# Squares of the later norms summed in pairs on GpSimd; table copies and in-chunk matrices re-ordered

## The edit

Norms 1 to 4 (all but the last block of the last norm) get a step on GpSimd: each odd squared tile is added to the even one before it, in place, and the stat waits for it and sums the four even tiles only. The table copies of layer 0 are put behind the last block of SSM rows on the queue, as four transfers in place of eight (the halves of `PHS` are swapped so that a table is copied whole). `KM` moves to other memory and is asked for earlier, within the convolution projection of layer 0 and after the SSM rows of layer 1; the second convolution block's result, the projected pooling weights and half of the gate tiles move to make room, and the second convolution block waits for two sets of staged rows to have left their buffer.

```diff
--- before.py
+++ after.py
@@ -180,8 +180,6 @@
                 yield whats
                 if i == 8 and pt < 3:
                     put("st1", l, pt + 1)
-                    if pt == 2:
-                        put("km_in", l)
                     state["sums"] = pt + 2
                 if i > 3:
                     step(state["rots"])
@@ -238,12 +236,12 @@
             step(ra)
             step(g0, 2)
             drain(ra)
-            want_tabs(l)
             step(g0, 2)
             ub = block("u", l, 3)
             step(ub, 2)
             step(g0, 2)
             drain(ub)
+            want_tabs(l)
             step(g0, 2)
             put("uc_pad", l)
             sc = None
@@ -270,6 +268,8 @@
                     for what in hc:
                         put(*what)
                     hc.clear()
+                if k == 9:
+                    put("km_in", l)
             for whats in blocks("p", l, (2, 3)):
                 for what in whats:
                     put(*what)
@@ -515,7 +516,7 @@
     UC = at("uc", [16, 2, 258], BF16, o_rd)
     PO = at("po", [4, NB, 512], BF16, o_rd)
     ACTB = at("actb", [NB, 8, 512], BF16, o_ra)
-    CV = [at("cv%d" % i, [4, 512], F32, o) for i, o in enumerate((o_rb, o_rb + 8192, o_x, o_x + 8192))]
+    CV = [at("cv%d" % i, [4, 512], F32, o) for i, o in enumerate((o_rb, o_x + 32768, o_x, o_x + 8192))]
     WC = at("wc", [16, 2, 9, 16], BF16, o_rc)
     W1 = at("w1", [16, 2, 128], BF16, o_rc + 9216)
     ZT = at("zt", [8, 128], BF16, o_rc)
@@ -527,8 +528,8 @@
     GR = at("gr", [32, 256], BF16, o_x)
     TAB = [at("tab%d" % i, [2, 4, 256], F32, o_x + 16384 + 8192 * i) for i in range(2)]
     YB = at("yb", [4, 2048], BF16, o_x + 16384)
-    KM = at("km", [8, 4, 128], BF16, o_rc + 9216)
-    WPR = at("wpr", [4, 1024], BF16, o_x + 32768)
+    KM = at("km", [8, 4, 128], BF16, o_rb + 8192)
+    WPR = at("wpr", [4, 1024], BF16, o_rb + 8192)
     TG = [at("tg%d" % i, [512], F32, o_x + 40960 + 2048 * i) for i in range(3)]
     LT = [at("lt0", [2, 512], F32, o_x + 40960), at("lt1", [2, 512], F32, o_x + 47104)]
     WGRF = at("wgrf", [4, 128], F32, o_x + 45056)
@@ -540,7 +541,7 @@
     EDGE = at("edge", [4, 4, 2, 2], F32, o_x + 63488 + 1792)
     assert NPT * 64 <= 1792
     ACC = [at("acc%d" % i, [3, 512], F32, o_x + 8192 * i) for i in range(2)]
-    GT = [at("gt%d" % i, [512], F32, o_rb + 2048 * i) for i in range(8)]
+    GT = [at("gt%d" % i, [512], F32, (o_x + 24576 if i > 3 else o_rb) + 2048 * i) for i in range(8)]
 
     ACCE = [at("acce%d" % i, [3, 512], F32, o_rc + 8192 * i) for i in range(2)]
 
@@ -596,6 +597,10 @@
     def col(i):
         return COLS[:, i:i + 1]
 
+    def paired(n, b):
+
+        return n > 0 and (n, b) != (4, 3)
+
     def norm_gain(n):
 
         return NL * LC if n == 4 else n // 2 * LC + 8 * (n % 2)
@@ -655,7 +660,7 @@
             sl = slice(2 * (hq % 2), 2 * (hq % 2) + 2)
             return TAB[hq // 2 % 2][:, 1, sl], TAB[hq // 2 % 2][:, 0, sl]
         n = hq % 3 if l else hq
-        return PHS[l][n][:, 0], PHS[l][n][:, 1]
+        return PHS[l][n][:, 1 - l], PHS[l][n][:, l]
 
     css = [l * LC + 64 for l in range(NL)]
     are, aim, ldt = ([COLS[:, css[l] + 16 * i:css[l] + 16 * i + 16] for l in range(NL)] for i in range(3))
@@ -734,9 +739,8 @@
                 e.wait_ge(V.sem, V.at("apply", 0, 1))
                 e.wait_ge(A.sem, A.at("turn_s", l, 2 * pt + 1))
                 for i in range(2):
-                    for k in range(2):
-                        to = TAB[pt][:, k, 2 * i:2 * i + 2]
-                        e.dma_start(out=to, in_=PHS[0][2 * pt + i][:, 1 - k]).then_inc(t.sem, t.tick(l, pt))
+                    to = TAB[pt][:, :, 2 * i:2 * i + 2]
+                    e.dma_start(out=to, in_=PHS[0][2 * pt + i][:, :]).then_inc(t.sem, t.tick(l, pt))
                 return
             if pt > 1:
                 e.wait_ge(V.sem, V.at("scan", l, pt - 2, 11))
@@ -760,7 +764,8 @@
 
         def km_in(l):
             t = ds("km")
-            e.wait_ge(P.sem, P.at("st1", l, 3))
+            e.wait_ge(V.sem, V.at("apply", 2 * l, 3))
+            e.wait_ge(P.sem, P.at("in_mats", l, 3, 1))
             e.wait_ge(ds("k_out").sem, ds("k_out").at(l))
             e.dma_start(out=KM[:, :], in_=s_k[:, :]).then_inc(t.sem, t.tick(l))
 
@@ -848,6 +853,12 @@
             for i in range(0, 8, 2):
                 e.dma_start(out=s_k[:, i:i + 2].rearrange("p i j t -> p (i j) t"), in_=ZT[:, :]).then_inc(t.sem, t.tick())
 
+        def square(n, b, kt):
+            if paired(n, b) and kt % 2:
+                e.wait_ge(A.sem, A.at("square", n, b, kt))
+                e.tensor_tensor(out=SQ[:, kt - 1], in0=SQ[:, kt - 1], in1=SQ[:, kt], op=ALU.add
+                                ).then_inc(G.sem, G.tick("pair", n, b))
+
         def load(n, key):
             t = ds("slot%d" % (n % NSLOT))
             e.wait_ge(P.sem, P.at(*key))
@@ -878,7 +889,7 @@
                 e.wait_ge(V.sem, V.at("k0", 0, 1))
             e.memset(HC[:, :, :, 0:4], 0.0).then_inc(G.sem, G.tick("hc_pad", l))
 
-        parts = dict(begin=begin, k_zero=k_zero, x_first=x_first, load=load, pt_in=pt_in, uc_pad=uc_pad, hc_pad=hc_pad)
+        parts = dict(begin=begin, k_zero=k_zero, x_first=x_first, square=square, load=load, pt_in=pt_in, uc_pad=uc_pad, hc_pad=hc_pad)
         for what, *at in order:
             if what in parts:
                 parts[what](*at)
@@ -919,7 +930,9 @@
             if n == 0 and b == 0:
                 e.wait_ge(V.sem, V.at("ones"))
             e.wait_ge(A.sem, A.at("square", n, b, 7))
-            chain(ps[:, i], [(ONESB[:, :], SQ[:, kt]) for kt in range(KT)]).then_inc(P.sem, P.tick("stat", n, b))
+            if paired(n, b):
+                e.wait_ge(G.sem, G.at("pair", n, b))
+            chain(ps[:, i], [(ONESB[:, :], SQ[:, kt]) for kt in range(0, KT, 2 if paired(n, b) else 1)]).then_inc(P.sem, P.tick("stat", n, b))
 
         def proj(key, n, m, b, h_of=None, slot_new=False):
             i = oldest()
@@ -1342,6 +1355,9 @@
             if m == 0:
                 if b == 0:
                     e.wait_ge(ds("k_out").sem, ds("k_out").at(l))
+                if b == 1:
+                    e.wait_ge(ds("stg2").sem, ds("stg2").at("c", l, 2))
+                    e.wait_ge(ds("stg3").sem, ds("stg3").at("p", l, 3))
                 for pt in (2 * b - 4, 2 * b - 3):
                     if b > 1:
                         e.wait_ge(ds("g_out%d" % pt).sem, ds("g_out%d" % pt).at(l))
```

## What the kernel has to compute

```python
def rms_norm(x, g):
    y = x * lax.rsqrt(jnp.mean(x * x, axis=-1, keepdims=True) + EPS)
    return y * g

h = rms_norm(x, norm1)                 # x: (2048, 1024) on each core
z = h @ w_in                           # 5120 columns, split into u_a, v_b, u_c, gates
y_a = s5_mixer(u_a, ...) @ ssm_w_proj  # 32 groups of 16 channels, 64 complex states each
y_b = conv_module(v_b, ...)            # GLU, 31 taps, layer norm, silu, projection
y_c = pool_mixer(u_c, ...)             # windows 2, 4, 8, 16
merged = gates[:, :, 0] * y_a + gates[:, :, 1] * y_b + gates[:, :, 2] * y_c
x = x + merged @ w_out
h = rms_norm(x, norm2)
x = x + (silu(h @ w_gate) * (h @ w_up)) @ w_down
# after both layers: rms_norm(x, final_norm)
```

## Where the time went without the edit

| | |
|---|---|
| time, median of 3 | 2056.85 us (2055.16 to 2387.34) |
| profiled execution: its time; span of the slowest core | 2053.78 us; 2051.9 us |
| spans of the 8 cores; granted clock | 2044.4 to 2051.9 us; 0.985 to 0.987 |
| TensorE busy (matmul) | 1946.4 us, 95% |
| VectorE, ScalarE, GpSimd busy | 988.8 us (48%), 630.2 us (31%), 84.9 us (4%) |
| chain that ended last | TensorE 89%, ScalarE 3%, VectorE 2% |
| summing matmuls of the norms | 160, with 31.1 us idle before them |
| one square on ScalarE, 128x512 | 624 ns |
| one update of `x` on VectorE, 128x512 | 686 ns |
| scan arithmetic on VectorE, 128x1024 | 1214 to 1220 ns |

### Profiler output for the unedited kernel

The page is one execution under the profiler, slowest core; times in us unless marked ns, Lnnn a source line. Parts: engine busy times, 40 slices in busy tenths (PEclk is TensorE's granted clock), DMA queues, the critical chain, the costliest instruction groups (busy, mean ns, idle before and its releaser), DMA issues.

```text
span 2051.9 us, 29007 instructions; the slowest of 8 cores (2044.4 to 2051.9 us)
## 1 busy us (share of the span) xinstructions
PE 1946.4 (95%) x10372; PEld 893.2 (44%) x10544; DVE 988.8 (48%) x1437; ACT 630.2 (31%) x1040; POOL 84.9 (4%) x166
## 2 busy tenths in 40 slices
PE   4699999999999999999999979999999999999996
PEld 1245444444444444444444434444444444444443
DVE  6779664444545444422444876444446223233235
ACT  6424762222332103121332258222224110101123
POOL 1001000000000000000000000000000000000000
PEclk9899999999999999999999989999999999999998
DMA  9638741221441133242384864212242220413104
GB/s 234 138 70 158 142 99 21 42 42 21 143 73 31 31 52 74 52 83 33 102 196 92 166 145 82 73 21 42 42 144 42 42 42 7 66 31 52 31 11 164
DMA packets 80171, 160.52 MB, mean 78 GB/s; under 512 B 17696, under 2 KB 50848, under 8 KB 77216
## 3 DMA queue, kind: packets, MB, share of 16 engines
q0 software_dynamic: 22352, 80.19, 23.5%
q1 hardware_dynamic: 55120, 77.41, 12.7%
q10 hardware_dynamic: 2560, 1.05, 0.3%
HBM read 195.68 MB, written 27.39 MB: 109 GB/s over the span
## 4 chain that ended last, share of the span: by engine, by line
PE 89%; ACT 3%; DVE 2%; issue 2%; SPq 2%; DMA 1%; ACTq 1%; DVEq 0%
PE ps L911 85%; PE ps L1068 2%; SPq L697 1%; PE ps L1048 1%; DMA km<-k_mid 1%; ACTq L1297 1%; DVE tmp L1433 1%; ACT sq L1268 1%; DVE tmp L1657 0%; PE ps L1015 0%; PE ps L1019 0%; DMA ud<-stg 0%; PE ps L995 0%; SPq L710 0%; SPq L739 0%
## 5 line engine op out<-in xcount | busy, mean ns | idle before, releaser
L911 PE MATMUL ps<-h,slot 128*128 128x512 bf16 x5255 | 1194.0, 380 | 18.5 <-DVE h L1436 6.9
L911 PEld LDWEIGHTS ps<-h,slot 128*128 128x128 bf16 x5376 | 525.8, 98 | 649.3 <-issue 23.8
L1433 DVE TENSOR_TENSOR actb<-ps,sgf 128x512 bf16<-128x512 f32 x176 | 121.5, 691 | 416.6 <-PE ps L911 396.6
L911 PE MATMUL ps<-actb,slot 128*128 128x512 bf16 x1379 | 304.2, 379 | 1.5
L1415 ACT ACTIVATE sgf<-ps 128x512 f32<-128x512 f32 x176 | 105.0, 597 | 630.3 <-PE ps L911 623.8
L1436 DVE SCALAR_TENSOR_TENSOR acc<-gt,ps 128x512 f32<-128x512 f32 x180 | 123.4, 687 | 238.2 <-PE ps L911 236.4
L1408 ACT ACTIVATE gt<-ps,hb 128x512 f32<-128x512 f32 x192 | 131.0, 687 | 332.8 <-PE ps L911 332.7
L911 PEld LDWEIGHTS ps<-actb,slot 128*128 128x128 bf16 x1408 | 137.8, 98 | 166.1
L1433 DVE TENSOR_TENSOR x<-ps,x 128x512 f32<-128x512 f32 x192 | 130.2, 689 | 134.1 <-PE ps L911 134.1
L854 POOL DMA_DIRECT2D slot<-wts x144 | 76.0, 530 | 1757.8 <-PE ps L911 1589.8
L1268 ACT ACTIVATE sq<-x 128x512 bf16<-128x512 f32 x160 | 94.5, 624 | 116.1 <-DVE x L1436 60.4
(11 more groups left out here) (137 smaller groups left out, 1004.9 us busy)
## 6 DMA issues: line engine op xcount, KB each, us to landing
slot<-wts POOLq DMA_DIRECT2D x150, 512.0 KB, 6.2
x<-xT SPq DMA_DIRECT2D x16, 512.0 KB, 17.1
x<-xT SPq DMA_DIRECT2D x4, 2048.0 KB, 16.4
x_mid<-x SPq DMA_DIRECT2D x4, 2048.0 KB, 8.5
x<-x_mid SPq DMA_DIRECT2D x4, 2048.0 KB, 17.2
outT<-x SPq DMA_DIRECT2D x4, 2048.0 KB, 6.7
uc<-stg SPq DMA_DIRECT2D x64, 64.0 KB, 6.3
hc<-stg SPq DMA_DIRECT2D x32, 128.0 KB, 2.8
```

Of the source, the lines that this page charges most:

```text
L911: ins = e.matmul(out, lhsT=a, rhs=b, start=k == 0, stop=k == len(pairs) - 1)
L1433: return e.tensor_tensor(out=out, in0=a, in1=b, op=op)
```

## On the chip

The edit hardly moved the run time (-0.35%).

The changed kernel takes 2048.24 us (median of 9) beside 2055.04 us for the kernel before on the same chips; the ratio is 0.9965 with an interval of 0.9953 to 0.9976, so it is about 7 us faster (4.9 to 9.7). The forecast was 25 us.

What follows compares the result with a forecast made beforehand. TensorE, busy 95% of the span at the upper clock level, was taken to bound the kernel. Gains of 13 + 4 + 8 = 25 us gave a forecast of 2031 us, range 2021 to 2043.

Steps and rivals of the forecast that it cites:

- The sums: Sums of squares on TensorE: fifteen of twenty norm blocks drop four matmuls each, 60 × 0.216 = 13 us.
- 1.85 us of slack: Before a block's stat: 3.46 us of two chains less about 1.6 us; an add of 1.0 to 1.5 should fit.
- The last SSM rows first: TensorE's 12.83 us wait for the last SSM rows: they gain about 5.6 us, counted as 4 us with later tables.
- what was foreseen: Layer 0's tables land later, and the scan and the in-chunk matrices behind it need them; net gain counted 4 us.
- The in-chunk matrices: Layer 1's wait for km, 9.54 us, goes, with its clock dip; the last tile's matmuls wait a little: 8 us.
- hidden by free banks: The second convolution block's new wait for its rows should be hidden by free banks; no cost counted.
- The way to no gain: Adds over 3 us or slowed beside VectorE delay every stat, waits drop TensorE's clock, tables land late: 2058 us.

## Afterwards

### Why the prediction was wrong

The time fell by 7 us, not by 25. Two things took most of the rest: the last add of a block came too late for its stat, in the second block of all four norms and the fourth of two, and moving a buffer to make room for the early matrices gave ScalarE a wait that cost layer 0 some 6 us.

- **The sums, forecast at 13 us.** That was 60 matmuls at 0.216 us, and the last add of a block was thought to fit into 1.85 us of slack before its stat. The matmuls were counted rightly, and the add was sized rightly (1.19 us). The step that failed is the slack, built up from the durations of one tile and taken for every stat. It was 1.76 us at the third stat of a norm but 0.99 at the second: ScalarE loads a table of 1.28 us before the first block's scale, VectorE starts that block's apply as much later, then makes six updates of `x` in a row, and the last square is late by that backlog. Into 0.99 us went the add with its hand-over, 1.29 us, and 0.90 by which the apply grew: 1.20 too much, and TensorE waited 1.17. (That the table load is what makes this stat tight is read from the trace; no run leaves it out.)
- **What the sums gave.** From the first to the fourth stat the four norms took 46.61, 50.07, 46.62 and 45.00 us on core 0 before and 46.69, 48.86, 46.50 and 43.78 us after, 2.5 us less in all. With 0.86 us for each of the three paired fourth stats that makes 5 us. With this part of the change alone the kernel gained 6.8 us (4.3 to 9.1). With the last add left out of the whole change, though TensorE then sums five tiles and not four, the waits were gone, the four stretches took 44.83, 48.28, 44.83 and 43.20 us, and the kernel was 13.8 us (9.7 to 17.9) faster than before.
- **Two smaller shares of that loss.** The first add runs beside the apply and stretches it from 5.39 to 6.29 us; without that add the wait before the second stat fell from 1.17 to 0.28 us. At the fourth stat of norms 1 and 3 GpSimd also issues weight loads, 0.57 us each, between the adds, and TensorE waited 0.91 us there. Without the first add that wait went too, so how much of it is the loads' is open.
- **The last SSM rows first, forecast at 4 us.** Right in its way, and low: alone 6.0 us (ratio 0.9971, 0.9956 to 0.9985). The rows were to gain 5.6 us, and on core 4 their issue did end 5.4 us earlier (99.13 before, 93.76 after). But TensorE could start 1.7 us after that end, where it had been 6.6, so it started 9.0 us earlier in the median of the cores; why the last rows land so much sooner is not shown. The later tables cost what was foreseen, a wait of 0.65 to 3.65 us, by core, for the matrices behind the scan.
- **The in-chunk matrices, forecast at 8 us.** Layer 1 did gain, 5.2 us over the median of the cores; 8 was read from core 4, whose wait of 9.54 us was longer than the 6.26 us of core 0. What failed is the sentence that the second convolution block's new wait would be hidden by free banks. That wait is for pooling rows whose last transfers were issued at about 190 us and landed at 203 on core 2. ScalarE idled 13.28 us for them, the banks stayed full, and `st2` needs just those banks. This part of the change alone left the time unchanged (1.0002, 0.9992 to 1.0012): layer 0's GLU matmuls, which take the SSM's output, began 6.0 us later and layer 1 was 5.2 us shorter. With the buffer put elsewhere and the wait gone, all else as changed, the kernel took 2040.22 us beside 2056.85, a gain of 13.8 us (9.7 to 17.7) and about twice that of the change as made. A kernel with both mended, this wait and the last add, was not run.
- **The sum.** 5 us of the norms, 6.2 of the rows and 5.2 of layer 1, less 6.0 for the new wait, are 10.4 us, by core 0 and by medians of the cores. The 6.0 is itself uncertain within the whole change: against the kernel without the wait, layer 0's GLU began some 2.5 us later on cores 0 to 3 of the changed kernel, and some 7 us later on the eight cores of the kernel with the last add left out. The 7 measured (4.9 to 9.7) are the slowest core's, and which core that is varies from run to run; the difference isn't settled further.
- **The way to no gain** that I named was adds of over 3 us, or adds slowed beside VectorE, with waits that drop TensorE's clock. The add took 1.35 us beside the apply, and the greater loss was VectorE's own, 0.90 us. Behind the wait of 1.17 us the granted clock stayed at its upper level, 2.4 GHz (1.00 from 549.8 to 564.0 us on core 0).

### What to carry to other kernels

Slack before a step is read from when its inputs are done in the trace, at each place where the step stands (here the last square, 0.99 us ahead at one stat and 1.76 at the next), not built up from the durations of one item, because an in-order engine may be working off a backlog. When work moves to an idle engine, look whether the next step waits for its last piece, and leave that piece out of the move: with three adds of four the kernel gained 13.8 us, with four 7. When a buffer is moved to let something start early, list what its new neighbours wait for, and follow the engine that takes over that wait to the banks it holds.

### What the runs showed of the hardware

GpSimd's add and VectorE's apply slow each other. Alone the add takes 1.16 us, beside the apply 1.35, and the eight operations of the apply, which read two tiles of SBUF, take 6.29 us for 5.39. The updates, with one input in PSUM, kept their pace with adds beside the later ones: 7 in 4.26 us, against 6 in 3.67 without. The Trainium skill (GPSIMD Engine Reference, Specifications) says that GpSimd shares its SBUF interfaces with VectorE, with contention when a VectorE instruction has two SBUF inputs; the trace agrees, with 0.90 us lost to one add.

The Trainium skill (GPSIMD Engine Reference, Elementwise) gives 4497 ns for an fp32 add of 2048 columns, as an estimate 1.1 us for 512; the trace agrees, with 1.16 us for bf16.

The 16 pooling transfers took SyncE 12.94 us to issue, and the slowest landed 12.8 us after its issue on core 2, the last at about 203. Their median was 7.5 us there, and 6.3 for all such transfers on the page of the profile before; a wait placed behind the last of a long train costs more than the median tells.
